# Identity matmuls on TensorE ahead of fifteen waits of a two-block transformer kernel

**Profiler page.** The page is one execution under the profiler, slowest core; times in us unless marked ns, Lnnn a source line. Parts: engine busy times, 40 slices in busy tenths (PEclk is TensorE's granted clock), DMA queues, the critical chain, the costliest instruction groups (busy, mean ns, idle before and its releaser), DMA issues.

```text
span 2375.5 us, 37364 instructions
## 1 busy us (share of the span) xinstructions
PE 2243.6 (94%) x14227; PEld 1867.4 (79%) x14227; DVE 1292.3 (54%) x2188; ACT 1053.7 (44%) x1847; POOL 942.8 (40%) x552
## 2 busy tenths in 40 slices
PE   5999899999999998999989999999988989999998
PEld 4888587899999986777778888877756777778777
DVE  3699737736663745388443223467566536441441
ACT  5566645424453535388354324444453224432341
POOL 0798424444554624200254444443302114443442
PEclk9999899999999998999999999999998979999999
DMA  8888022222222212100123323332200002333332
GB/s 278 258 264 275 24 62 63 63 58 67 76 67 71 71 45 86 54 1 2 54 89 97 107 80 97 103 116 80 76 1 2 2 19 80 91 103 87 91 102 84
DMA packets 337940, 204.82 MB, mean 86 GB/s; under 512 B 6701, under 2 KB 335991, under 8 KB 337783
## 3 DMA queue, kind: packets, MB, share of 16 engines
q1 hardware_dynamic: 332747, 194.03, 27.3%
q10 hardware_dynamic: 5036, 8.66, 1.1%
HBM read 200.47 MB, written 2.19 MB: 85 GB/s over the span
## 4 chain that ended last, share of the span: by engine, by line
PE 50%; issue 19%; POOL 7%; DVE 3%; ACT 2%; DVEq 1%; POOLq 0%; ACTq 0%
PE ps L670 11%; PE ps L671 11%; PE ps L672 11%; POOL w_lo L595 5%; PE ps L2280 4%; PE ps L2281 4%; PE ps L2282 4%; PE ps L2600 1%; PE ps L3639 1%; PE ps L2628 1%; PE ps L3624 0%; ACT w_hi L638 0%; PE ps L3635 0%; POOL w_lo L621 0%; PE ps L3607 0%
## 5 line engine op out<-in xcount | busy, mean ns | idle before, releaser
L595 POOL TENSOR_TENSOR w_lo<-raw,w_hi 128x1024 fp32r<-128x1024 f32 (+3 forms) x200 | 485.4, 2428 | 987.6 <-ACT w_hi L638 987.6
L670 PE MATMUL ps<-x_hi,w_hi 128*128 128x512 f32 (+1 forms) x1304 | 489.1, 375 | 30.2 <-DVE x_lo L1573 10.2
L671 PE MATMUL ps<-x_lo,w_hi 128*128 128x512 f32 (+1 forms) x1304 | 475.5, 365 | 0.0
L672 PE MATMUL ps<-x_hi,w_lo 128*128 128x512 f32 (+1 forms) x1304 | 474.9, 364 | 0.0
L638 ACT ACTIVATE w_hi<-raw 128x1024 fp32r<-128x1024 f32 (+3 forms) x230 | 244.7, 1064 | 499.7 <-PE ps L672 494.0
L670 PEld LDWEIGHTS ps<-x_hi,w_hi 128*128 128x128 f32 x1304 | 251.4, 193 | 85.7 <-issue 20.3
L671 PEld LDWEIGHTS ps<-x_lo,w_hi 128*128 128x128 f32 x1304 | 251.8, 193 | 40.4 <-issue 3.8
L672 PEld LDWEIGHTS ps<-x_hi,w_lo 128*128 128x128 f32 x1304 | 251.2, 193 | 38.4
L670 PE MATMUL ps<-g_hi,w_hi 128*128 128x512 f32 (+1 forms) x704 | 257.3, 365 | 3.4 <-POOL w_lo L595 1.4
L671 PE MATMUL ps<-g_lo,w_hi 128*128 128x512 f32 (+1 forms) x704 | 255.9, 363 | 0.0
L672 PE MATMUL ps<-g_hi,w_lo 128*128 128x512 f32 (+1 forms) x704 | 255.3, 363 | 0.0
(11 more groups left out here) (449 smaller groups left out, 4175.1 us busy)
## 6 DMA issues: line engine op xcount, KB each, us to landing
raw<-in_ffn_w_up SPq DMA_DIRECT2D x52, 512.0 KB, 3.8
ada_tail<-in_ada_w SPq DMA_DIRECT2D x22, 1024.0 KB, 8.1
raw<-in_w_up SPq DMA_DIRECT2D x44, 512.0 KB, 3.8
ada_s<-in_ada_w SPq DMA_DIRECT2D x20, 1024.0 KB, 7.9
zq<-in_ffn_w_up SPq DMA_DIRECT2D x72, 256.0 KB, 2.9
raw<-in_conv_w_pw SPq DMA_DIRECT2D x24, 512.0 KB, 6.6
raw<-in_ffn_w_down SPq DMA_DIRECT2D x16, 704.0 KB, 4.4
raw<-in_w_down SPq DMA_DIRECT2D x16, 704.0 KB, 4.5
```

Source lines behind the costliest of these rows:

```text
L595: pool.tensor_tensor(M.w_lo[:, slot, 0:K * P], M.raw[:, slot, 0:K * P], M.w_hi[:, slot, 0:K * P].bitcast(F32), ALU.subtract).then_inc(lo_r ...
L670: pe.matmul(o, wh, hi[:, k, t0:t0 + tn], start=first, stop=False)
L671: pe.matmul(o, wh, lo[:, k, t0:t0 + tn], start=False, stop=False)
L672: return pe.matmul(o, wl, hi[:, k, t0:t0 + tn], start=False, stop=last)
```

**Starting point.**

- median time, and the fastest execution: 2381.84 us; 2376.89 us
- the profiled execution's own time: 2377.28 us
- its span: 2375.5 us
- TensorE matmuls busy: 2243.6 us (94%), 14227 records
- TensorE weight loads busy: 1867.4 us (79%)
- VectorE, ScalarE, GpSimd busy: 54%, 44%, 40%
- mean granted clock of TensorE: 0.972 of full

**Task.**

```
for i in range(2):                                    # first block
    a = modulate(rmsnorm(h, norm1_g[i]), sh1, sc1)
    y = conformer_conv(a, ...) if i == 0 else window_attention(a, a_ctx, ...)
    h = h + g1 * y
    b = modulate(rmsnorm(h, norm2_g[i]), sh2, sc2)
    h = h + g2 * conv_ffn(b, ffn_w_up[i], ffn_w_dw[i], ffn_b_dw[i], ffn_w_down[i])
...
x = rmsnorm(h, final_g)
proj = rms_norm(x, mix_norm_g) @ w_in                 # second block
x = x + concatenate([out_a, out_b, out_m]) @ w_out
x = x + conv_ffn_2(rms_norm(x, ffn_norm_g), w_up, conv_w, conv_b, w_down)
```

**Modification.** A function `keep_on` multiplies the identity (128 x 128, f32) by itself n times, into a part of PSUM that nobody holds at that point and that the next product there opens anew. It is called ahead of waits in TensorE's program, with a fixed count for each; in some places the wait for the PSUM pair is moved up in front of it. Nothing reads the results. The counts add up to 363. Hunks that only place one more call are named below the diff.

```
...
@@ -671,8 +671,18 @@
         pe.matmul(o, wh, lo[:, k, t0:t0 + tn], start=False, stop=False)
         return pe.matmul(o, wl, hi[:, k, t0:t0 + tn], start=False, stop=last)
 
+    def keep_on(pe, o, n):
+
+        for _ in range(n):
+            pe.matmul(o, ident, ident, start=True, stop=True, skip_group_check=True)
+
+    KEEP_ON = {("up10", 2): 16, ("w_out", 2): 14, ("up20", 2): 10, ("w_in", 0): 16}
+
     def chunk_start(pe, name, it, u):
         q0 = Q0[name]
+        if isinstance(it, int) and (name, 4 * it + u) in KEEP_ON:
+            pe.wait_ge(evac, done(q0 + 4 * it + u - 3))
+            keep_on(pe, M.pair((q0 + u) % 4, 0, P), KEEP_ON[name, 4 * it + u])
         pe.wait_ge(lo_ready, done(q0 + 4 * it + u + 1))
         if name == "pw1" and u % 2 == 0:
             pe.wait_ge(gate_ready, done(2 * it + u // 2))
...
@@ -700,6 +710,8 @@
                     continue
                 if k == 0:
                     chunk_start(pe, name, 0, u)
+                if u == 0 and k == 0 and norm in ("n10", "ln"):
+                    keep_on(pe, M.pair(0 if norm == "n10" else (Q0[name] + 1) % 4, 0, P), 34)
                 if u == 0 and isinstance(norm, Deferred):
                     pe.wait_ge(norm.x, done(k + 1))
                 elif u == 0:
...
@@ -728,6 +740,8 @@
                         continue
                     if k == 0 and part == 0:
                         chunk_start(pe, name, 0, u)
+                    if u == 0 and part == 0 and k < 2:
+                        keep_on(pe, M.pair((Q0[name] + 1) % 4, 0, P), KEEP_NORM[norm][1 + k])
                     if u == 0 and part == 0:
                         pe.wait_ge(half_x, done(8 * ni + k + 1))
                     elif u == 0:
...
@@ -1213,12 +1227,16 @@
             dve.wait_ge(sq_used, done(sums_before(name) + n - 1))
         dve.tensor_tensor(M.n_t[:, 0, t0:t1], M.n_sq[:, n % 2, t0:t1], M.n_t[:, 0, t0:t1], ALU.add).then_inc(sq_used, 1)
 
+    KEEP_NORM = {"n20": (22, 7, 8), "n11": (14, 7, 12), "n21": (12, 3, 11)}
+
     def half_sums(pe, norm, part):
 
         t0, t1 = PARTS[norm][part]
         nb, q = (t1 - t0) // P, NORM_Q[norm]
+        pe.wait_ge(evac, done(q - 3 + part))
+        if part:
+            keep_on(pe, M.pair((q + part) % 4, SEQ, SEQ + P), KEEP_NORM[norm][0])
         pe.wait_ge(sq_used, done(sums_before(norm) + (7, 9)[part]))
-        pe.wait_ge(evac, done(q - 3 + part))
         o = M.pair((q + part) % 4, SEQ, SEQ + P)[0:nb, :]
         for b in range(nb):
             mm = pe.matmul(o, M.pick[:, 3 - b:3 - b + nb], M.n_t[:, 0, t0 + b * P:t0 + (b + 1) * P], start=(b == 0),
...
@@ -1800,6 +1818,7 @@
 
         i = NN["ln"]
         pe.wait_ge(evac, done(NORM_Q["ln"]))
+        keep_on(pe, M.pair((Q0["pw2"] + 1) % 4, 0, P), 40)
         for k in (0, 2, 4, 6):
             if k < 4:
                 pe.wait_ge(ln_sum_p, k // 2 + 1)
...
@@ -1809,6 +1828,7 @@
                 mm = pe.matmul(stat_rows("ln"), M.pick6[:, 5 - b:11 - b], ln_square(k)[:, b * P:(b + 1) * P],
                                start=(k == 0 and b == 0), stop=(k == 6 and b == 5))
         mm.then_inc(stat_ready, 1)
+        keep_on(pe, M.pair((Q0["pw2"] + 1) % 4, SEQ, SEQ + P), 12)
         rows_back_pe(pe, "ln")
 
     def ln_square(k):
...
```

More of the change, by code:

```diff
@@ L2253, in z_product @@
         x, j, m = Z[i], n + PLAIN, 7 * n + i
+        if m == 0:
+            pe.wait_ge(evac, done(Q0["up00"] + 2 * (PLAIN - 2) + 2))
+            keep_on(pe, first_half(j, 0)[:, 0:P], 16)
         pe.wait_ge(z_lo, m + 1)
@@ L2777, in rotate @@
         def rotate(n):
+            if n == 0:
+                keep_on(pe, rope_ps(0)[:, 0:P], 14)
             pe.wait_ge(evac, done(q0 + n + 1))
@@ L2826, in prep_pe @@
         pe.wait_ge(q_lo, done(8))
+        keep_on(pe, M.pair(DUP_PAIR[0], 0, P), 15)
         def both_halves(g):
@@ L2907, in attn_pe @@
         pe.wait_ge(fr_ready, done(2))
+        pe.wait_ge(turn_c, done(3))
+        keep_on(pe, M.ps[:, 2048:2048 + P], 16)
         pe.wait_ge(turn_c, done(5))
@@ L4096, in _ @@
                 pe.wait_ge(evac, done(Q0["w_out"]))
+                keep_on(pe, M.pair(0, 0, P), 30)
                 S_S.after(pe, "mv")
```

**Predicted.** TensorE, busy for 94% of the span, was taken to bound the kernel; 36 us of pushed-back products less 27 us of clock gain less 5 us of later waits made about 4 us slower: 2385 us, in 2354 to 2402 us.

**Outcome.** Slower: a run takes 0.86% more time than it did.

The changed kernel takes 2398.68 us (median, 2393.99 to 2401.33), the kernel before, timed beside it, 2379.36 us. The ratio is 1.0086, 95% interval 1.0071 to 1.0101: slower by 0.9%, some 20 us. One of the four executions of the kernel before took 3550.83 us, far above the other three (2376.21 to 2381.84), and the ratio leaves it out. The profiled execution has a span of 2399.5 us, 24.0 us more than before.

A forecast was written before the change was run, and what follows sets the result against it.

The forecast's parts named there:

- later waits: TensorE waits after the added matmuls: the delay swallows them, as the next operand has then arrived, giving back some 5 us.
- The price of one identity matmul: Every added matmul: about 0.22 us at full clock, from six plain f32 matmuls recorded as twelve taking 1.47 us.
- The rival: Added matmuls: each takes only 0.12 us, they end with the waits, the whole clock gain stays: 2355 us; no chance given.
- 363 take 80 us in 44 us of waits: All places of the change: the new matmuls overrun the waits and push the products back by 36 us.
- The overshoot at the other places: Matmuls outlasting their waits: 40, 12 and 34 take 8.8, 2.6 and 7.5 us in 4.64, 1.42 and 4.11 us.
- the rows: Profile rows of the kernel before, cited for the lengths of waits and of matmuls, such as 4.64 us in the layer norm.
- About 27 us to gain: Changed waits: keeping the clock up there saves about 27 us of slowed work.
- Six tenths: Share of missing clock counted as gain; in the layer norm 6.8 us cost about 4.2 us, the rest being idle anyway.
- some 40 us: Missing full clock put down to the changed waits, out of 66 us, leaving out recurrent mixer, start and other places.
- The recurrence: Recurrent mixer, nothing added: three 20 us stretches at 0.74, 0.75 and 0.51, together 20 us of missing clock, not counted as gain.

**Why the prediction came out on the right side and too small.**

The main cause, outright: the identity matmuls, called fillers here, last longer than the waits that they fill, and three groups of them start late, two when the wait is over and one in the middle of it. In the trace of the changed kernel they take 92.5 us, idle time falls by only 36.3 us (131.9 to 95.6) and the rest of TensorE's busy time by 32.2 us (2243.6 to 2211.4): 92.5 less 36.3 less 32.2 is the 24.0 us by which the span grew. (The three parts make up the span, so this sum always closes; the runs show the cause.) With the three late groups left out the kernel took 2387.15 us; with about half of the other matmuls left out as well 2369.28 us, 8 us under the kernel before; with all waits but no matmul 2376.73 us, the time of the kernel before.

The forecast was 4 us slower: 80 us of fillers, less 44 us of waits, less 5 us of later waits, less 27 us from the clock. The measured time lies in the stated range, but the loss is some 20 us, about five times the forecast. Against the three parts above, the fillers came out 12.5 us longer, the idle time that they took up 12.7 us less, and the slowed work that went 5.2 us more than forecast.

- **The price of one identity matmul: right.** It was put at 0.22 us, from six f32 matmuls that are recorded as twelve and take 1.47 us. The 40 in the layer norm took 9.14 us, 0.229 each. The rival, that each is one record of 0.12 us, is out: 363 matmuls are 726 records. The Trainium skill, "FP8 and Floating Point Precision", section "TensorE Precision Notes", says that true FP32 takes four passes through the array; an estimate from that page, 4 x 128 columns at 2.4 GHz, is 0.213 us, and the trace's 0.229 us agrees within a tenth.

- **"363 take 80 us in 44 us of waits": this step failed.** It took every filler to start with its wait, at full clock. Three groups do not. The 30 ahead of the third layer's attention stand in the program behind the very wait that held TensorE: 3.89 us of idle time, then 9.38 us of fillers, of which the first 5 us read a clock of 0.50. The 15 ahead of the doubling of the keys begin after 1.91 us of idle time and take 5.24 us for their 30 records. Of the first norm's wait of 4.43 us, 2.02 us pass before its 34, which stand behind a wait for the weights' low part and then take 10.81 us. So all the fillers together cost 92.5 us where 80 was reckoned, and took up 36.3 us of idle time where 44 and, by later waits, 5 more were reckoned. Read from the shift between the traces, these three add 8.7, 3.3 and 5.1 us, 17 of the 24. Taken out together they gave 11.5 us back. With the 30 alone moved ahead of the wait into a free PSUM pair, the kernel took 2388.7 us, 10 us less than the change with the same number of matmuls; 7.9 us of it lie at that place in the traces. The diff and the trace of the kernel before could have shown it: the wait in front of that call is the wait for the last eviction, and the trace names that eviction's VectorE instruction (line 3246) as what ended the attention's wait of 3.89 us.

- **The overshoot at the other places: right in kind.** Twice as long as the wait is what the rows had said (8.8 us in 4.64, 2.6 in 1.42, 7.5 in 4.11), and at the layer norm the span grew by 4.3 us. With the three late groups out, leaving out about half of the others cut 29.7 us of fillers for 2.5 us of idle time in the traces, and made the kernel 17.9 us faster.

- **"About 27 us to gain" from the clock: near in busy time, but the working was off and the kernel did not win as much.** Six tenths of "some 40 us" is 24 us; 27 is six tenths of some 46. The mean granted clock rose from 0.972 to 0.983, and TensorE's busy time outside the fillers fell by 32.2 us. But with the three late groups out and about half of the other fillers left, where the clock stayed up too (0.981 to 0.987 in its five executions), the kernel won only 8 us in all. That is net of fillers that still overran: in that run's trace 37.3 us of them stand for 27.4 us less idle time (131.9 to 104.5). And part of the slowness had been hidden: the products behind a norm wait for VectorE's operand tiles. At the norm of the first feed-forward part one product waited 0.26 us at half clock and 0.95 us at full clock, and that place won 1.2 us although its matmuls got 3.8 us shorter. How the rest divides between overrun and hidden slowness is not shown. The Trainium skill, "TensorE: Matmul & The Clock Gate", section "HAM oscillation — how this bites in real kernels", reckons the penalty of a low clock as its duration times (1 - 1.2/2.4), half of it. An estimate from that page for the change is (1 - 0.972) x 2375.5 less (1 - 0.983) x 2399.5, 26 us of full clock (what a mean clock lacks, times the span, is that half). No run here won that much in its median, the best 8 us.

- **The recurrence: right.** Nothing was added there, and its stretches at 0.74, 0.75 and 0.51 of the clock before read 0.74, 0.76 and 0.50 after.

- **The waits that the change moved or added: no cost**, as the sum had it without saying so; with the matmuls alone taken out the ratio was 0.9998 (0.9988 to 1.0008).

What stays open: how much the three late groups cost to the microsecond. It is 17 us by the shift between the traces and 11.5 us by the medians with and without them. Of the gap, 2.7 us are that the trace of the change is its slowest execution (2401.33 us, the median 2398.68). Some 3 us more are places that got slower in the trace without these groups; as the trace without any matmul is slower by 2.0 and 1.3 us at the same places, they may be no more than the difference between two executions.

**What to carry to other kernels.**

Work that only keeps an engine's clock up must be shorter than the wait, by its measured length (an f32 matmul is two records here, 0.229 us for 128 columns), and must be issued before the wait that it covers, into memory that is free earlier: the same 30 matmuls added 8.7 us behind their wait and 0.8 us ahead of it. Before pricing the clock by the slowed work, see what the products behind the wait stand on next: where another engine paces the operands, part of the slowness was free.

**What was not expected.**

Fillers that start late run in part at half clock themselves, and what stands behind them gains little. The 30 ahead of the third layer's attention began, after 3.89 us of standing still, at a granted clock of 0.50 and ended at 1.00; yet the 20 us of attention behind them read 0.83, with another low stretch in them (in the kernel before, without fillers, the first 20 us of it read 0.75). TensorE's other work up to the recurrence fell from 47.0 to 45.7 us, against 9.38 us of fillers. These are stretches of the changed kernel, the fillers first:

```profile
1717.00:1722.00 5.00, 5.00 (x23) 0.50 0.35 105
1722.50:1726.00 3.50, 3.50 (x34) 1.00 0.00 0
1726.00:1746.00 20.00, 18.60 (x112) 0.83 0.00 0
```

With the same 30 started as soon as the last product had ended, without standing still, they ran at the full clock, and the 20 us behind them read 0.91:

```profile
1710.00:1717.00 7.00, 7.00 (x64) 1.00 0.45 136
1717.00:1737.00 20.00, 17.67 (x114) 0.91 0.01 4
```

A late start does not always meet the low clock. In that same run the 15 ahead of the doubling of the keys, which were not touched, again began after 1.91 us of idle time; they took 3.62 us at a clock of 1.00 and not 5.24 us. Why the clock differed there is open.

```profile
1003.70:1007.40 3.70, 3.65 (x31) 1.00 0.13 40
```
